# One of four weight sums per sub-unit computed on GpSimd, in the seven-product blocks of an MLP

**Trace summary.** One profiled execution on the slowest core, in us unless ns is written; L12 is line 12 of the kernel. 1 busy time (PEld: TensorE's weight loads), 2 busy tenths in 40 slices (PEclk: granted clock), 3 DMA queues, 4 the chain that ended last, 5 costly groups with the idle time before them and its releaser, 6 DMA issues.

```text
span 2145.8 us, 31955 instructions
## 1 busy us (share of the span) xinstructions
PE 2111.0 (98%) x11815; PEld 1814.5 (85%) x11815; DVE 1772.5 (83%) x1966; ACT 968.2 (45%) x1222; POOL 326.0 (15%) x198
## 2 busy tenths in 40 slices
PE   6999999999999999999999999999999999999998
PEld 4688888777777888889999999999888888888886
DVE  7987677678778635799989989989899898988988
ACT  5343434333344224455555555555634443444453
POOL 1000000000000001000000000000055463554634
PEclk9999999999999999999999999999999999999999
DMA  9976656664554442457767777775565566476664
GB/s 361 356 238 221 214 173 220 204 192 151 156 165 160 137 177 79 171 162 241 232 219 237 230 221 223 239 236 162 185 227 182 191 235 221 152 252 239 235 228 165
DMA packets 324766, 444.75 MB, mean 207 GB/s; under 512 B 20301, under 2 KB 184465, under 8 KB 319001
## 3 DMA queue, kind: packets, MB, share of 16 engines
q1 hardware_dynamic: 320642, 419.02, 59.2%
q10 hardware_dynamic: 3992, 23.93, 2.9%
HBM read 383.10 MB, written 59.79 MB: 206 GB/s over the span
## 4 chain that ended last, share of the span: by engine, by line
PE 84%; DVE 5%; DMA 4%; issue 3%; ACT 1%; DVEq 1%; SPq 1%; POOL 0%; POOLq 0%; ACTq 0%
PE pair L979 27%; PE pair L981 26%; PE pair L980 26%; DMA gf_item<-in_w_ada 2%; DMA am_item<-in_w_ada 1%; PE pair L1202 1%; DVE sw_lo L2828 1%; PE pair L1086 1%; PE pair L1060 1%; SPq L758 0%; DVE t_raw L2764 0%; DVEq L2732 0%; PE pair L1077 0%; DMA w_raw<-in_w_in 0%; PE pair L1126 0%
## 5 line engine op out<-in xcount | busy, mean ns | idle before, releaser
L979 PE MATMUL pair<-v_op,hid_r 128*128 128x512 f32 x896 | 348.9, 389 | 1.4 <-issue 1.1
L981 PE MATMUL pair<-v_op,hid_r 128*128 128x512 f32 x896 | 348.6, 389 | 0.0
L980 PE MATMUL pair<-v_op,hid_r 128*128 128x512 f32 x896 | 348.6, 389 | 0.0
L2932 DVE TENSOR_TENSOR v_op<-v_raw,v_op 128x1024 fp32r<-128x1024 f32 x192 | 295.6, 1561 | 55.8 <-ACT v_op L2072 54.8
L979 PE MATMUL pair<-in_hi,w_hi 128*128 128x512 f32 (+1 forms) x832 | 340.3, 409 | 0.0
L2072 ACT ACTIVATE v_op<-v_raw 128x1024 fp32r<-128x1024 f32 x192 | 203.2, 1060 | 275.1 <-PE pair L981 268.0
L981 PE MATMUL pair<-in_hi,w_lo 128*128 128x512 f32 (+1 forms) x832 | 322.3, 387 | 0.0
L980 PE MATMUL pair<-in_lo,w_hi 128*128 128x512 f32 (+1 forms) x832 | 321.2, 386 | 0.0
L1937 ACT ACTIVATE sw_hi<-sw_raw 128x1024 fp32r<-128x1024 f32 x196 | 207.4, 1058 | 214.7 <-PE pair L981 146.5
L3187 POOL TENSOR_TENSOR v_sum<-v_raw,v_raw 128x512 f32<-128x512 f32 x60 | 149.2, 2514 | 950.1 <-DVE v_raw L2947 950.1
L979 PE MATMUL pair<-in_hi,sw_hi 128*128 128x256 f32 x896 | 254.0, 283 | 2.7 <-DVE pair L2835 1.9
(11 more groups left out here) (326 smaller groups left out, 4097.7 us busy)
## 6 DMA issues: line engine op xcount, KB each, us to landing
v_raw<-in_w_mlp_out SPq DMA_DIRECT2D x128, 512.0 KB, 5.2
sw_raw<-in_w_mlp_in SPq DMA_DIRECT2D x112, 512.0 KB, 5.5
hid_r<-hid_scratch SPq DMA_DIRECT2D x112, 512.0 KB, 6.4
am_item<-in_w_ada SPq DMA_DIRECT2D x64, 512.0 KB, 8.3
af_item<-in_w_ada SPq DMA_DIRECT2D x64, 512.0 KB, 4.8
w_raw<-in_w_in SPq DMA_DIRECT2D x96, 256.0 KB, 3.4
w_raw<-in_w_in SPq DMA_DIRECT2D x160, 128.0 KB, 3.3
ag_item<-in_w_ada SPq DMA_DIRECT2D x32, 512.0 KB, 4.7
```

Of the source, the lines that this page charges most:

```text
L979: pe.matmul(dst, a[0], b[0], start=start, stop=False, skip_group_check=onto)
L980: pe.matmul(dst, a[0], b[1], start=False, stop=False, skip_group_check=onto)
L981: return pe.matmul(dst, a[1], b[0], start=False, stop=stop, skip_group_check=onto)
L2932: dve.tensor_tensor(v_op[i % 4][:, 1, :], raw_of(u, p)[:, h, :], v_op[i % 4][:, 0, :].bitcast(F32), ALU.subtract).then_inc(v_lo, 1)
```

**Old kernel.**

| what | value |
|---|---|
| median of 3 runs | 2146.02 us (2144.93 to 2146.25) |
| profiled execution, its own time | 2147.79 us |
| its span | 2145.8 us |
| TensorE matmuls busy | 2111.0 us, 98% |
| VectorE busy | 1772.5 us, 83% |
| ScalarE busy | 968.2 us, 45% |
| GpSimd busy | 326.0 us, 15% |
| granted TensorE clock, mean | 0.999 |

**Computes.**

```python
D_MODEL = 2048; SEQ = 512; D_FF = 4 * D_MODEL

def squared_relu_mlp(h, w_mlp_in, w_mlp_out):
    return jnp.square(jax.nn.relu(h @ w_mlp_in)) @ w_mlp_out

h = rmsnorm(x, g_pre_mlp[i]) * (1.0 + scale_f) + shift_f
y = squared_relu_mlp(h, w_mlp_in[i], w_mlp_out[i])
x = x + gate_f * rmsnorm(y, g_post_mlp[i])
```

**Modification.** The first sum, A21 + A22, is issued by GpSimd and no longer by VectorE, in all 28 sub-units, as one instruction of 128x1024. Its waits are the same: both quarters have arrived, and the residual of P4 of the sub-unit before is done. The other three sums stay on VectorE.

```diff
-            def sum_1(u):
-                for role in (A21, A22):
-                    done, count = sw_arrived(u, role)
-                    dve.wait_ge(done, count)
-                if u:
-                    dve.wait_ge(sw_lo_done, step_end(u - 1, F_P4))
-                dve.tensor_tensor(sw_tile(u, SUM)[:, :, :], sw_tile(u, A21)[:, :, :], sw_tile(u, A22)[:, :, :], ALU.add)\
-                    .then_inc(sw_sum, 1)
...
                 if u == 0:
-                    sum_1(0)
                     sum_3(0)
                 split_lo_step(n0 + F_P1)
...
                 split_lo_step(n0 + F_P3)
-                if u + 1 < SUBS:
-                    sum_1(u + 1)
                 make_c22(u)
                 if u + 1 < SUBS:
                     sum_3(u + 1)
...
             x1_root(2)
             x1_root(TB - 1)
+            def sum_1(u):
+                for role in (A21, A22):
+                    done, count = sw_arrived(u, role)
+                    pool.wait_ge(done, count)
+                if u:
+                    pool.wait_ge(sw_lo_done, step_end(u - 1, F_P4))
+                pool.tensor_tensor(sw_tile(u, SUM)[:, :, :], sw_tile(u, A21)[:, :, :], sw_tile(u, A22)[:, :, :], ALU.add)\
+                    .then_inc(sw_sum, 1)
+
+            for u in range(SUBS):
+                sum_1(u)
             pool.wait_ge(gf_col, GF_COL_0 + 4)
```

**After the run.** The kernel now needs 1.2% more time.

The changed kernel takes 2170.41 us (median of 4 runs, 2169.48 to 2172.83), against 2145.75 us for the kernel before beside it: 24.7 us more, ratio 1.0117, 95% interval 1.0106 to 1.0129. The profiled execution took 2169.48 us with a span of 2167.0 us, 21.2 us longer than before, at the same granted clock (0.999).

A forecast was written before the change was run, and what follows sets the result against it. TensorE was taken as the bound, 20.2 us per sub-unit; 14 x 1.9 + 13 x 0.2 is 29 us, less some 2 us slack and less for quick loads, gave +22 us: 2168 us, range 2152 to 2186.

The forecast's parts named there:

- That nothing could be gained: Stage of the sub-units: TensorE sets the time at 20.2 us per sub-unit, so relieving VectorE gains nothing beyond the first sub-unit.
- VectorE's 34 us: The first sums taken off VectorE, 1.22 us in each of 28 sub-units, claimed not to be on the path.
- The 1 or 2 us that the forecast hoped for at the first sub-unit: The only gain claimed possible from taking the sum off VectorE: 1 or 2 us at the first sub-unit.
- The loop through A21's load: Fourth sum frees A21's slot, load, first sum, third sum, P1 residual, next fourth sum: 22.1 us in odd sub-units against 20.2.
- 1.9 us x 14 = 27 us: Odd sub-units: the lengthened load loop exceeds TensorE's 20.2 us by 1.9 us, lost 14 times.
- The length of the GpSimd sum: The 128x1024 first sum on GpSimd: 4.3 us, estimated from 128x512 sums of median 2.27 us, against VectorE's 1.22.
- VectorE slowing beside a running GpSimd adds little: While GpSimd computes its sum, VectorE mostly waits, so its slowing was claimed to add little; no size given.
- even sub-units would lose 0.2 us each: Even sub-units: waiting closes up and the loop comes to 20.4 us against 20.2, so 0.2 us lost, 13 times.
- 2 of slack: Deduction from the summed loop losses: some 2 us of slack, used up once.
- some 5 for quick loads: Further deduction from the summed loop losses where loads land under 5.5 us; the prediction stated no separate size.

**Why the prediction was right in its number and wrong in half of its mechanism.**

**The main cause.** The change takes a 1.22 us sum off VectorE and puts about 2 us back in its place, in every sub-unit: in the even ones because a VectorE operation with two SBUF inputs stands still while GpSimd computes its sum, in most odd ones (9 of 13) because VectorE waits for the result. VectorE's order of work is what TensorE's next products hang on, so TensorE pays. That an operation is stretched with nobody waiting for the sum was shown alone: an added GpSimd sum with an unused result made the kernel 38.3 us slower. The kernel went from 2145.75 to 2170.41 us, +24.7; in the trace 39.8 us of stretched VectorE operations and 18.2 us of waits stand against 34.1 us removed, 23.9 us more, and the span grew by 21.2.

**That nothing could be gained: held, as far as the trace shows.** The forecast took TensorE to set the pace and VectorE's 34 us to be off the path. TensorE was idle before the stage's first-of-three matmuls for only 4.3 us in all, so 34 us less on VectorE had next to nothing to buy; no run took the sums off VectorE without putting them on GpSimd. The 1 or 2 us that the forecast hoped for at the first sub-unit were not there: GpSimd's first sum, from 934.28 for 3.95 us, stretched an activation sum on VectorE beside it to 4.38 us from 2.29, and TensorE entered the stage 0.9 us later.

**The loop through A21's load: the wait was right, its size was not.** The forecast said that A21 lands so late in odd sub-units that GpSimd can't start earlier than about when VectorE did, and that the longer sum then delays P1's residual. So it was: the sum began on the landing and VectorE idled 2.03 us. With only those first sums on GpSimd that run at the end of an odd sub-unit, the kernel took 10.9 us more, where the forecast had 1.9 us x 14 = 27 us. A hold on GpSimd of much the same length that reads nothing, with the sum left on VectorE, cost 10.1 us; with A21's load cut to a quarter, which made it land some 1.4 us sooner, the hold cost only 3.4 us. Two terms of the loop were off, in opposite directions. It was forecast at 22.1 us and took 20.40 (1008.44 to 1028.84), nearly all of the difference by the sum's length. And it was held against 20.2 us as the pace of every sub-unit, by which 20.4 would have cost only 0.2 us x 14 = 3 us; but in the profiled executions the 13 odd ones took 19.4 to 21.1 us from their P1 residual to the next one's before the change, mean 20.19, and 20.4 to 22.2 after it, mean 21.15. In 11 of the 13 the growth is 1.0 to 1.1 us, just that of the way from P3's residual to P1's (3.74 to 4.73 us in most).

**The length of the GpSimd sum: mis-sized.** It was estimated at 4.3 us from two 128x512 sums of the second product, and took 2.70 us (median of 28, 2.57 to 3.95). Those shorter sums were timed beside a busy VectorE, so their 2.07 us minimum was probably no price of the work: from the 2.13 us of a 128x760 sum and the 2.70 us of a 128x1024 one, a 128x512 sum is estimated at 1.6 us. No run timed one alone. The Trainium skill, in "GPSIMD Engine Reference", section 3.1 on elementwise work, has GpSimd's add at 1.96 times VectorE's for 2048 float32 elements; here it is 2.70 against 1.22, 2.2 times, for 1024.

**"VectorE slowing beside a running GpSimd adds little": wrong, and the step that failed.** The forecast took VectorE to be mostly waiting then, so that even sub-units would lose 0.2 us each. In them A21 has landed by then, GpSimd starts right behind P4's residual, and VectorE has work: a gate-vector step of 0.75 us took 2.90. With the odd sub-units' sums alone on GpSimd, which run just there, the kernel took 9.85 us more, where the forecast's terms come to about 3. The Trainium skill, in "SBUF — State Buffer", section "SBUF: two separate sides", calls the port pair that the two engines share an exclusive lock: whoever starts first holds it for the whole instruction. The trace agrees both ways: the VectorE step ended 0.55 us after the sum, and where VectorE was in first (a residual from 1152.89, the sum from 1153.06) it kept its 1.22 us and the sum took 3.32. The rows, from VectorE's timeline and from GpSimd's:

```profile
1152.89 1.22 DVE L2819 TENSOR_TENSOR sw_lo<-sw_raw,sw_hi 128x1024 fp32r<-128x1024 f32 x1
```

```profile
1153.06 3.32 POOL L3169 TENSOR_TENSOR sw_raw<-sw_raw,sw_raw 128x1024 f32<-128x1024 f32 x1 [19.52 <-DMA sw_raw<-in_w_mlp_in]
```

**So the sum came out by luck, by errors that offset.** 27 and 3 us, less 2 of slack and some 5 for quick loads, for which no row was given, were forecast as +22; measured, each half cost about 10 us. The number 2168 was near 2170.41 for a reason that was half wrong. What stays open is why the two halves together (20.8 us) are less than the whole (24.7): the interval of each half reaches about 3 us to either side, and no run tells noise from an effect of one half on the other.

**What to carry to other kernels.**

An operation with SBUF inputs moved from a busy VectorE to GpSimd was not off VectorE here (34.1 us removed, 58.0 added). So price such a move at GpSimd's duration less what overlaps with VectorE's idle time or with operations that have but one SBUF input, and compare that with VectorE's own duration. Ask also what releases it: where an input lands just ahead of its use, the longer sum is a wait of its consumer. A duration read from rows in which two engines ran side by side can hold their contention, and need not be the price of the work alone.

**What the runs showed of the hardware that was not expected.**

The stretch depends on the operation's inputs. Beside the sum of 1024.88 to 1027.60 the column operation at 1025.24, with one input in PSUM, kept its 0.43 us, and so did eight others that ran wholly beside a GpSimd sum (0.42 or 0.43 us), while of the 19 operations with both inputs in SBUF that began after the sum beside them 18 took 1.98 to 2.21 us longer. Five memsets on GpSimd, which read nothing, stretched no residual (1.23 us at most), and neither did four. They are also shorter (1.48 us for the five) and wrote 80 partitions, so whether it is the missing read alone that spared VectorE was not separated.

A 128x760 GpSimd add of two small constant tiles took 2.13 us (median) and lengthened a VectorE operation by 1.57 to 1.65 us in 21 of the stage's 27 cases (0.51 to 1.41 in the others): it did so though its result went nowhere and its inputs were no weights.
